# Moving the four mLSTM heads of a two-block network into the stream of the input projections

## Chip, cores and metric

The kernel runs on one core of a Trainium2 chip. The metric is the device time of one execution in microseconds (us); lower is better. Engines are called by the profile's names: PE is TensorE, DVE is VectorE, ACT is ScalarE, POOL is GpSimd, SP is SyncE (here only a DMA queue).

## What is computed

Two network blocks run one after the other on 512 tokens of width 1024, all in float32. The change lies in the second block, in its mixer, of which this is the part that matters:

```python
proj = h @ w_in + b_in
xm, om, ip, fp, us, ga, gb = jnp.split(proj, IN_SPLITS, axis=-1)
xc = jax.nn.silu(_causal_dwconv(xm, w_mlstm_conv, b_mlstm_conv)).reshape(Bsz, S, MLSTM_HEADS, MLSTM_VDIM)
q = jnp.einsum('bshc,hcd->bhsd', xc, w_mlstm_q)
k = jnp.einsum('bshc,hcd->bhsd', xc, w_mlstm_k)
v = xm.reshape(Bsz, S, MLSTM_HEADS, MLSTM_VDIM).transpose(0, 2, 1, 3)
hm = _mlstm_chunkwise(q, k, v, ip.transpose(0, 2, 1), fp.transpose(0, 2, 1))
hm = _standardize(hm).transpose(0, 2, 1, 3).reshape(Bsz, S, MLSTM_WIDTH).astype(h.dtype)
y_a = (hm * mlstm_norm_gain * jax.nn.sigmoid(om)) @ w_mlstm_down
ys = jax.nn.gelu(_s5_ssm(us, ...))
val, gate = jnp.split(ys @ w_s5_glu, 2, axis=-1)
y_b = val * jax.nn.sigmoid(gate)
y = jax.nn.sigmoid(ga) * y_a + jax.nn.sigmoid(gb) * y_b
```

xm, om, ga and gb are each 1024 wide, so eight chunks of 128 columns each. A head has 256 columns of xm, keys and queries of 128, values of 256. The kernel computes the recurrence of a head as one masked score matrix over all 512 tokens, with a denominator per token.

## The kernel before

**Weights.** All weights of products pass as 113 tiles of 128 x 2048 floats (16 blocks of 128 x 128). SP loads a tile into one of two `raw` buffers once POOL has finished with the tile two earlier; ACT rounds it (`whi`, in `hi_upto`); POOL subtracts to get the remainder (`wlo`, four pieces, each counted on `lo_split`); PE multiplies. A product of a weight block is three matmuls (high x high, high x low, low x high), 128 x 512 each. One projection chunk is 8 blocks, 24 matmuls, half a tile.

**Order.** Each engine runs its own list, written out by hand, and waits on semaphores. Products alternate between two PSUM banks, pool "G": the product after next needs the bank that ACT has to evict first (`take`, then an ACTIVATE). ACT's `take(name)` first calls `hi_upto`, which rounds the tile after the one that `name` ends in, and for that waits until SP has loaded it; only then does ACT evict. There are four banks "T" and two "O" for everything else.

**The stream.** In the list `SPILLED` stand xm0 to xm7, om0 to om7, ga0 to ga7, gb0 to gb7 (k = 0 to 31). PE computes them without a break (`for k, name in enumerate(SPILLED)`), ACT evicts each with its bias (om, ga, gb through Sigmoid) and sends it to memory (`spill`). Between them stand steps of the S5 branch: `run_inputs`, `run_outputs` on PE; on ACT `runs_out` and `y_back` (8 and 4 DMAs) and the four `gelus`.

**The heads.** After gb7, SP loads XM (two chunks of xm) and SO (two chunks of sigmoid(om)) of a head back from memory. For a head h, in this order of need: DVE `conv` over XM, ACT `silus`, DVE `conv_out` (splits into XCh, XCl), PE `mlstm_qk` (products mq, mk, in the G banks), ACT `head_qk`, PE `mlstm_scores` (four products), DVE `weighted` (scores times decay E, which ACT `head_decay` made with Exp), PE `mlstm_values` (W times V; column 257 of V is ones, for the denominator), DVE `values_out` (statistics; it stops in the middle for ACT's square root), ACT four scaled rows into H, PE `mlstm_back` (transposes H), DVE `head_out`, ACT Bhi, DVE `head_low` (Blo).

**The stage behind.** For n = 0 to 7 PE computes gv, gg (from the S5 branch) and md (from the heads' Bhi, Blo), one tile in all. SP waits for DVE's `heads_done`, then loads GB (the norm's gain and bias), then for each n the gates (ga and gb of that chunk) and one weight tile. DVE combines. I call it the gated stage.

Of the kernel before, what the change touches and what calls it, by code (L numbers as in the profile page):

```python
# [20 lines left out]
ALU = mybir.AluOpType  # L21
# [3 lines left out]
P = 128  # L25
S = 512
NT = S // P
# [27 lines left out]
SPILLED = [f"{nm}{n}" for nm in ("xm", "om", "ga", "gb") for n in range(DC)]  # L55

# [13 lines left out]
def plan_chunks():  # L70
# [5 lines left out]
    ch += [(n, 8) for n in SPILLED]  # L76
    for h in range(ML_H):
        ch += [(f"mq{h}", 2), (f"mk{h}", 2)]
# [80 lines left out]
def build(nc, d, out):  # L159
    ctx = ExitStack()  # L160
    with ctx:
# [146 lines left out]
        YC = at("YC", [P, 4, STEPS, RUN], offC)  # L308
# [16 lines left out]
        XM = [at(f"XM{i}", [P, 2, S + 3], offA + 4160 * i) for i in range(2)]  # L325
        SO = at("SO", [P, 2, 2, S], offA + 8320)
# [4 lines left out]
        cur2 = [offY + 2048]  # L331

        def iny(name, shape):
            n = 4 * int(np.prod(shape[1:]))
            t = at(name, shape, cur2[0])
            cur2[0] += (n + 31) // 32 * 32
            assert cur2[0] <= offY + 16384, name
            return t
        negM = IF
        NBd = iny("NBd", [P, NT, P])  # L340
        H = iny("H", [P, NT, ML_DV])
        E = [rest(f"E{i}", [P, 1280]) for i in range(2)]
        CA = rest("CA", [P, 2, S])
# [72 lines left out]
        def _(pe):  # L416
# [347 lines left out]
            for k, name in enumerate(SPILLED):  # L764
                gemm(name, Ahi, Alo)
                if k == 2:
                    run_inputs()
                if k in (8, 9):
                    run_outputs(k - 8)
                if k == 24:  # L770

                    pe.wait_ge(sem("ifr_ready"), T.due("ifr_ready"))
                    ps, where = bank("T")
                    for x in range(2):
                        for i in range(NT):
                            ins = pe.transpose(ps[:, (x * NT + i) * 4:(x * NT + i) * 4 + 4],
                                               gr[1 - x][0:4, i * P:(i + 1) * P], ident[0:4, 0:4])
                    done(ins, "aec", where)

            def mlstm_values(h):
                pe.wait_ge(*taken(f"v{h}.0"))
                pe.wait_ge(*taken(f"v{h}.1"))
                pe.wait_ge(sem("mw_ready"), T.due("mw_ready", NT))
                for i in range(NT):
                    ps, where = bank("O" if i < 2 else "G")
                    for j in range(i + 1):
                        at_ = [0, 512, 896, 1152][j] + (i - j) * P
                        ins = pe.matmul(ps[:, 0:ML_DV + 1], W[:, at_:at_ + P], V[:, j, :],  # L790
                                        start=(j == 0), stop=(j == i))
                    done(ins, f"mn{h}.{i}", where)

            def mlstm_back(h):
                for i in range(NT):
                    pe.wait_ge(*taken(f"mn{h}.{i}"))
# [25 lines left out]
            pe.wait_ge(sem("negM_ready"), T.due("negM_ready"))  # L822
            mlstm_front(0)
            mlstm_qk(0)
            mlstm_scores(0)
            mlstm_qk(1)
            for h in range(ML_H):
                mlstm_values(h)
                if h < ML_H - 1:
                    mlstm_front(h + 1)  # L830
                    mlstm_scores(h + 1)
                mlstm_back(h)
                if h < ML_H - 2:
                    mlstm_qk(h + 2)


# [26 lines left out]
        def _(act):  # L863
# [303 lines left out]
            def gelus(c):  # L1167

                act.wait_ge(sem(f"yc_in{c}"), 16)
                act.activation(Fb[0][:].rearrange("p (n j) -> p n j", j=STEPS), YC[:, c].rearrange("p j n -> p n j"),  # L1170
# [9 lines left out]

            for k, name in enumerate(SPILLED + [""]):
                if name:
                    ps = take(name)
                    if k >= 3:
                        act.wait_ge(sem(f"spilled{k % 3}"), 16 * (k // 3))
                    kind, n = name[:2], int(name[2:])
                    act.activation(stage[k % 3][:], ps[:], ACT.Identity if kind == "xm" else ACT.Sigmoid,  # L1187
                                          bias=p_(f"b_{kind}", n)).then_inc(taken(name)[0], 1)
                if k:
                    act.wait_ge(*taken(SPILLED[k - 1]))  # L1190
                    act.dma_start(spill[k - 1], stage[(k - 1) % 3][:]).then_inc(sem(f"spilled{(k - 1) % 3}"), 16)

                if k == 5:
                    act.wait_ge(sem("if_d"), A.due("if_d"))
                    act.activation(gr[0][32:36], gr[0][32:36], ACT.Exp, scale=-1.0).then_inc(sem("act_step"), 1)
                    act.wait_ge(sem("act_step"), A.did("act_step"))
                    act.activation(gr[0][32:36], gr[0][32:36], ACT.Ln, bias=1.0).then_inc(sem("if_a"), 1)
                    act.wait_ge(sem("if_a"), A.did("if_a"))
                if k == 13:
# [11 lines left out]
                if k == 0:  # L1211
                    runs_in()
                    toeplitz_in()
# [1298 lines left out]
```

## Time and profile before

| | us |
|---|---|
| median of 3 runs | 1704.12 (1703.9 to 1704.78) |
| the profiled execution, its own time | 1700.81 |
| span of its trace | 1699.0 |
| PE busy | 1517.5 (89%) |
| DVE, ACT, POOL busy | 869.0, 590.4, 639.1 |

The page cuts the span into 40 slices of 42.5 us. PE is at 9 tenths or nearly so in most of them; slices 25 to 27 (about 1020 to 1147 us) show 5, 6 and 6, and there the clock that TensorE was granted falls to 0.6 to 0.7 of full speed. A shorter dip is at slice 31 (about 1275 us), which the change doesn't touch.

### The profile page before, as it was taken

The numbers are of one execution on the slowest core, as the hardware profiler recorded it, in microseconds if no ns is written. First come the engines' busy times: TensorE is split into PE (matmuls) and PEld (weight loads), VectorE is DVE, ScalarE is ACT, GpSimd is POOL, SyncE is SP. The second block draws the span as 40 slices with busy tenths as digits, with TensorE's granted clock in tenths as the row PEclk, the third lists the DMA queues.
The fourth block names the chain that finished last, engine by engine and source line by source line (L and its number), as shares of the span: only waits on it lengthen the run. The fifth ranks groups of instructions, "written<-read, shape, count | busy, mean of one in ns | idle before, by whom it ended". The sixth has DMA issues, their size and how long they took to land. (4 is left out here: it accounts for less than half of the span.)

```text
span 1699.0 us, 19548 instructions
## 1 busy us (share of the span) xinstructions
PE 1517.5 (89%) x7136; PEld 1217.2 (72%) x7136; DVE 869.0 (51%) x1516; ACT 590.4 (35%) x859; POOL 639.1 (38%) x456
## 2 busy tenths in 40 slices
PE   4999889797999999997999995669994999999995
PEld 3778645576888788875788884448883788888884
DVE  4655278626767786597151105645546333333336
ACT  4333277115222121225242633533326322232232
POOL 2334100033646464554342442004551344444441
PEclk9999889898999999997899996779996999999998
DMA  6232100043656454213633533114422223223221
GB/s 271 64 115 75 48 1 2 1 161 142 211 176 210 151 205 156 95 50 118 145 138 81 177 140 110 50 38 149 146 77 74 75 89 110 75 99 103 96 100 50
DMA packets 48183, 185.72 MB, mean 109 GB/s; under 512 B 12960, under 2 KB 14112, under 8 KB 33248
## 3 DMA queue, kind: packets, MB, share of 16 engines
q1 hardware_dynamic: 32544, 169.72, 28.6%
q10 hardware_dynamic: 15552, 14.81, 3.3%
q8 instruction: 57, 0.93, 0.2%
q14 instruction: 30, 0.25, 0.1%
HBM read 169.71 MB, written 12.58 MB: 107 GB/s over the span
## 5 line engine op out<-in xcount | busy, mean ns | idle before, releaser
L1343 POOL TENSOR_TENSOR wlo<-raw,whi 128x512 fp32r<-128x512 f32 x448 | 633.4, 1445 | 1025.6 <-ACT whi L876 1025.5
L445 PE MATMUL bank<-Ahi,whi 128*128 128x512 f32 x1088 | 437.0, 402 | 22.2 <-issue 8.5
L446 PE MATMUL bank<-Alo,whi 128*128 128x512 f32 x1088 | 429.1, 394 | 0.0
L447 PE MATMUL bank<-Ahi,wlo 128*128 128x512 f32 x1088 | 428.6, 394 | 0.0
L876 ACT ACTIVATE whi<-raw 128x2048 fp32r<-128x2048 f32 x113 | 216.4, 1915 | 250.8 <-PE bank L475 217.0
L445 PEld LDWEIGHTS bank<-Ahi,whi 128*128 128x128 f32 x1088 | 207.6, 191 | 70.9 <-issue 17.3
L446 PEld LDWEIGHTS bank<-Alo,whi 128*128 128x128 f32 x1088 | 207.7, 191 | 45.6 <-issue 3.1
L447 PEld LDWEIGHTS bank<-Ahi,wlo 128*128 128x128 f32 x1088 | 207.4, 191 | 44.0
L473 PE MATMUL bank<-whi,Bhi 128*128 128x512 f32 x496 | 195.6, 394 | 5.3 <-POOL wlo L1343 5.3
L474 PE MATMUL bank<-wlo,Bhi 128*128 128x512 f32 x496 | 194.5, 392 | 0.0
L475 PE MATMUL bank<-whi,Blo 128*128 128x512 f32 x496 | 194.4, 392 | 0.0
L473 PEld LDWEIGHTS bank<-whi,Bhi 128*128 128x128 f32 x496 | 94.1, 190 | 26.4 <-POOL wlo L1343 7.0
L474 PEld LDWEIGHTS bank<-wlo,Bhi 128*128 128x128 f32 x496 | 94.2, 190 | 19.4
L475 PEld LDWEIGHTS bank<-whi,Blo 128*128 128x128 f32 x496 | 93.9, 189 | 19.8
L1676 DVE CUSTOM_DVE_ANT_0 junk<-adaw,cB 128x1024 f32<-128x1024 f32 x48 | 80.2, 1672 | 20.6 <-DMA adaw<-in_ada 15.6
L2208 DVE TENSOR_SCALAR FG<-GP,par 128x512 f32<-128x512 f32 x22 | 12.0, 547 | 147.4 <-ACT GP L1324 147.4
L454 PE MATMUL bank<-con,N 128*128 128x128 f32 x128 | 29.3, 390 | 55.2 <-ACT F L916 19.9
L454 PEld LDWEIGHTS bank<-con,N 128*128 128x128 f32 x128 | 21.4, 199 | 62.4 <-issue 44.6
L1085 ACT ACTIVATE G<-bank 128x512 f32<-128x512 f32 x32 | 19.1, 598 | 130.6 <-PE bank L447 130.6
L1885 DVE TENSOR_TENSOR G<-G 128x512 f32<-128x512 f32 x32 | 32.3, 1009 | 62.7 <-ACT G L1085 62.7
L1187 ACT ACTIVATE stage<-bank,par 128x512 f32<-128x512 f32 x32 | 21.9, 687 | 114.9 <-PE bank L447 101.4
L1407 DVE TENSOR_TENSOR X<-X,bank 128x512 f32<-128x512 f32 x40 | 27.5, 687 | 44.5 <-PE bank L475 43.4
(379 smaller groups left out, 1916.3 us busy)
## 6 DMA issues: line engine op xcount, KB each, us to landing
raw<-in_ws SPq DMA_DIRECT2D x113, 1024.0 KB, 5.0
adaw<-in_ada SPq DMA_DIRECT2D x48, 512.0 KB, 4.7
spill<-stage ACTq DMA_DIRECT2D x32, 256.0 KB, 2.0
X<-in_x SPq DMA_DIRECT2D x8, 512.0 KB, 5.5
gates<-spill SPq DMA_DIRECT2D x16, 256.0 KB, 5.3
w1k<-in_w1k SPq DMA_DIRECT2D x1, 2048.0 KB, 15.5
w1v<-in_w1v SPq DMA_DIRECT2D x1, 2048.0 KB, 19.7
XM<-spill SPq DMA_DIRECT2D x8, 256.0 KB, 2.9
```

Of the source, the lines that this page charges most:

```text
L445: pe.matmul(ps[:], wh, hi[:, k], start=(k == 0), stop=False)
L446: pe.matmul(ps[:], wh, lo[:, k], start=False, stop=False)
L447: ins = pe.matmul(ps[:], wl, hi[:, k], start=False, stop=(k == kn - 1))
L454: ins = pe.transpose(ps[0:cols, i * width:i * width + rows], s, ident[0:rows, 0:rows])
L473: pe.matmul(ps[:], h, wh, start=(k == 0), stop=False)
L474: pe.matmul(ps[:], h, wl, start=False, stop=False)
L475: return pe.matmul(ps[:], l, wh, start=False, stop=stop)
L876: act.activation(whi[n % 2][:], raw[n % RAW][:], ACT.Copy).then_inc(sem("hi_split"), 1)
L1343: pool.tensor_tensor(wlo[slot][:, part], raw[slot][:, part], rd(whi[slot][:, part]), ALU.subtract).then_inc(sem("lo_split"), 1)
L1407: tt(x, x, ps[:], ALU.add).then_inc(taken(n)[0], 1)
L1676: dve.tensor_tensor_reduce(junk[:], adaw[t % 3][:], cB[:], 1.0, 0.0, ALU.mult, ALU.add, mod[:, t:t + 1]).then_inc(sem("ada_used"), 1)
L1885: tt(r[:], r[:], r[:], ALU.mult).then_inc(sem("dve_step"), 1)
```

## The change

The heads are no longer a stage of their own: head h starts inside the stream, after product 13, 17, 22 or 26, and its steps stand between the following projections. In the weight tiles mq and mk of the head move with it. To allow this, buffers move: XM, H and CA get space of their own, E and the two SO lie in a region free by then, the S5 result gets a buffer GE in place of F. XM and SO are loaded by ACT's queue instead of SP's, each as soon as its chunks have been spilled. ga and gb are spilled without Sigmoid; ACT applies it to the loaded gates in the gated stage. Value tiles go two to a bank, and the denominators get products of their own, one column each, in one bank. DVE runs the gate rows ahead of `run_states`, and splits the S5 result between the steps of head 0.

```diff
+HEAD_AT = [13, 17, 22, 26]
...
+    for k, n in enumerate(SPILLED):
+        ch.append((n, 8))
+        if k - 1 in HEAD_AT:
+            h = HEAD_AT.index(k - 1)
+            ch += [(f"mq{h}", 2), (f"mk{h}", 2)]
...
+        SO = [at("SO0", [P, 2, S], offB + 8192), at("SO1", [P, 2, S], offY + 10240)]
+        E = [at("E0", [P, 1280], offB + 16384 + 4096), at("E1", [P, 1280], offB + 16384 + 10240)]
...
+                for p in range(2):
+                    ps, where = bank("O")
+                    for i in range(2 * p, 2 * p + 2):
...
+                            ins = pe.matmul(ps[:, i % 2 * ML_DV:(i % 2 + 1) * ML_DV], W[:, at_:at_ + P],
+                                            V[:, j, 0:ML_DV], start=(j == 0), stop=(j == i))
...
+                        ins = pe.matmul(ps[:, i:i + 1], W[:, at_:at_ + P], V[:, j, ML_DV:ML_DV + 1],
+                                        start=(j == 0), stop=(j == i))
...
+                for h, b in enumerate(HEAD_AT):
+                    if k == b + 5:
+                        mlstm_back(h)
+                    if k == b:
+                        mlstm_front(h)
+                    elif k == b + 1:
+                        mlstm_qk(h)
+                    elif k == b + 2:
+                        mlstm_scores(h)
+                    elif k == b + 3:
+                        mlstm_values(h)
...
+                if k == 10:
+                    runs_out()
+                    load_xm(0)
+                    load_xm(1)
+                if k == 13:
+                    y_back()
+                if k == 12:
+                    silus(0)
+                if k in (16, 18):
+                    gelus(k - 16)
+                    gelus(k - 15)
+                for h, b in enumerate(HEAD_AT):
+                    if k == b + 6 or (k == len(SPILLED) and b + 6 >= k):
+                        head_high(h)
+                    if k == b + 1:
+                        head_in(h)
+                        head_qk(h)
+                        head_decay(h)
+                        if h < ML_H - 2:
+                            act.wait_ge(sem("conv_done"), h + 1)
+                            load_xm(h + 2)
+                    if k == b + 2:
+                        load_so(h)
+                    if k == b + 4:
+                        if h < ML_H - 1:
+                            silus(h + 1)
+                        head_rows(h)
...
+                    if x == 2:
+                        act.wait_ge(sem(f"gates_in{n % 3}"), 32 * (n // 3 + 1))
+                        act.activation(gates[:, n % 3], gates[:, n % 3], ACT.Sigmoid).then_inc(sem("gates_ready"), 1)
...
-            tiles(n_s5, n_s5 + 1)
...
-            for h in range(2, ML_H):
-                sp.wait_ge(sem("so_used"), L.due("so_used"))
-                load_so(h)
-                tiles(n_s5 + h - 1, n_s5 + h)
-            n_heads = n_s5 + 3
+            n_heads = n_s5
+            whole_spill()
             sp.wait_ge(sem("heads_done"), L.due("heads_done"))
```

Three places show how instructions move. On PE, before the change, the values of head 0 (W and V) are followed at once by the front of head 1 (the mask row from IF, the transposes of XM), its scores (QK) and the transposes of H:

```order
L447 MATMUL bank<-XCh,wlo_54 128x512
L790 MATMUL bank<-V,W 128x257 x10
L803 MATMUL bank<-IF,con 128x512
L454 MATMUL bank<-con,XM_194 128x128 x8
L819 MATMUL bank<-QK 128x512
L819 MATMUL bank<-QK 128x384
L819 MATMUL bank<-QK 128x256
L819 MATMUL bank<-QK 128x128
L454 MATMUL bank<-con,H 128x128 x8
```

After it, the values and the one-column denominators of head 0 stand on PE between projection ga0 and projection ga1 (products of Ahi, Alo):

```order
L442 MATMUL bank<-Alo,whi_52 128x512
L443 MATMUL bank<-Ahi,wlo_54 128x512
L769 MATMUL bank<-V,W 128x256 x10
L776 MATMUL bank<-V,W 128x1 x10
L441 MATMUL bank<-Ahi,whi_52 128x512
```

A head's other steps stand between projections in the same way. On ACT, before, the square root and the rows H of head 0 come between the decay (E) of head 1 and the queries of head 2:

```order
L1245 ACTIVATE E_204<-NBd,AEC 128x128 x2
L1267 ACT_TABLE_LOAD
L1267 ACTIVATE sd<-sd 128x4
L1275 ACTIVATE H<-bank,nmr,sd 128x256 x4
L1279 ACTIVATE Bhi<-F_75 128x512
L1279 ACTIVATE Bhi<-F_76 128x512
L1252 ACTIVATE QK<-bank 128x512 x2
```

After, from the eviction of ga1 (k = 17) on, ACT does the Silu of head 1 (CA), then the square root and rows of head 0, then evicts ga2, then two Gelus, then the V, queries and keys of head 1:

```order
L1258 ACTIVATE stage_189<-bank,par 128x512
L1262 DMA spill<-stage_188 128x512
L1177 ACT_TABLE_LOAD
L1177 ACTIVATE CA<-CA 128x512 x2
L1214 ACT_TABLE_LOAD
L1214 ACTIVATE sd<-sd 128x4
L1221 ACTIVATE H<-bank,nmr,sd 128x256 x4
L1258 ACTIVATE stage_187<-bank,par 128x512
L1262 DMA spill<-stage_189 128x512
L1171 ACT_TABLE_LOAD
L1171 ACTIVATE GE_172<-YC 128x512
L1171 ACTIVATE GE_173<-YC 128x512
```

So the eviction of the projection ga2 now stands behind the steps of two heads. On SP, before, the last three weight tiles loaded ahead of the wait for `heads_done` are tiles 68, 69 and 70, the tiles of n = 0, 1 and 2; the piece begins at the second last of them:

```order
L2256 DMA raw_50<-in_ws 128x2048 [waits lo_split]
L2332 DMA SO<-spill 128x512 [waits so_used]
L2332 DMA SO<-spill 128x512
L2256 DMA raw_49<-in_ws 128x2048 [waits lo_split]
L2350 DMA GB<-in_ln1g 128x1024 [waits heads_done]
L2350 DMA GB<-in_ln1b 128x1024
L2357 DMA gates<-spill 128x512 x2
L2256 DMA raw_50<-in_ws 128x2048 [waits lo_split]
```

After, the stream's loop ends with tile 68, and the first tile behind the wait is 69, that of n = 1:

```order
L2288 DMA raw_49<-in_ws 128x2048
L2284 REGISTER_ALU
L2284 COMPARE_AND_BRANCH
L2364 DMA GB<-in_ln1g 128x1024 [waits spilled2,heads_done,spilled1,spilled0]
L2364 DMA GB<-in_ln1b 128x1024
L2371 DMA gates<-spill 128x512 x2
L2294 DMA raw_50<-in_ws 128x2048 [waits lo_split]
```

So two tiles that were loaded ahead of the wait are now loaded behind it, and behind GB and the gates of n = 0.

## Rows read from the trace of the kernel before

**Rows 1.** Busy time by stretch: stream, heads. Granted clock, DMA share, GB/s last.
```profile
820.00:1029.10 209.10, 202.02 (x1115) 168.77 (x1114) 39.84 (x51) 80.77 (x78) 83.05 (x64) 0.98 0.44 131
1029.10:1147.50 118.40, 70.50 (x234) 50.67 (x234) 72.59 (x176) 52.43 (x90) 6.14 (x4) 0.70 0.19 67
```

**Rows 2.** Timeline of PE in the heads: start, us, form, [idle before <-releaser].
```profile
1063.40 4.51 PE L790 MATMUL bank<-V,W 128*128 128x257 f32 x20
1067.84 1.12 PE L803 MATMUL bank<-IF,con 4*128 4x512 f32 x2
1068.89 1.10 PE L454 MATMUL bank<-con,XM 128*128 128x128 f32 x8
1069.83 1.02 PE L819 MATMUL bank<-QK 128*128 128x512 f32 x2
...
1145.58 1.94 PE L454 MATMUL bank<-con,H 128*128 128x128 f32 x8 [5.25 <-ACT H L1275]
1147.17 0.78 PE L445 MATMUL bank<-YShi,whi 128*128 128x512 f32 x1
```

**Rows 3.** Timeline of ACT at the stream's end: evictions of gb6, gb7.
```profile
1023.82 0.69 ACT L1187 ACTIVATE stage<-bank,par 128x512 f32<-128x512 f32 x1 [2.95 <-PE bank L447]
1029.26 0.69 ACT L1187 ACTIVATE stage<-bank,par 128x512 f32<-128x512 f32 x1 [4.75 <-PE bank L447]
```

**Rows 4.** Timeline of PE in the stream: first S5 products of `run_outputs`.
```profile
884.04 3.68 PE L744 MATMUL bank<-UG,TOEG 128*128 128x64 f32 x32
```

**Rows 5.** Timeline of ACT in a head: V, Silu, square root, rows H.
```profile
1092.83 1.09 ACT L1232 ACTIVATE V<-bank 128x512 f32<-128x512 f32 x2 [6.57 <-PE bank L454]
1093.93 1.28 ACT L1176 ACT_TABLE_LOAD   x1
1095.22 1.29 ACT L1176 ACTIVATE CA<-CA 128x512 f32<-128x512 f32 x2
...
1100.63 1.28 ACT L1267 ACT_TABLE_LOAD   x1
...
1102.89 1.93 ACT L1275 ACTIVATE H<-bank,nmr,sd 128x256 f32<-128x256 f32 x4 [0.76 <-ACT sd L1267]
```

**Rows 6.** Stream: ACT's issue of 8 DMAs, a Gelu; DVE's convolution of a head.
```profile
918.22 6.84 ACTq L1158 DMA_DIRECT2D y_runs<-YG  x8
954.26 1.13 ACT L1170 ACTIVATE F<-YC 128x512 f32<-128x512 f32 x1
1036.61 4.80 DVE L1942 SCALAR_TENSOR_TENSOR CA<-XM,par,CA 128x512 f32<-128x512 f32 x6
```

**Rows 7.** Timeline of PE in the stream around one idle place.
```profile
928.56 0.47 PE L445 MATMUL bank<-Ahi,whi 128*128 128x512 f32 x1 [2.25 <-POOL wlo L1343]
...
929.86 0.63 PE L447 MATMUL bank<-Ahi,wlo 128*128 128x512 f32 x1
...
932.42 0.63 PE L447 MATMUL bank<-Ahi,wlo 128*128 128x512 f32 x1
```

**Rows 8.** Behind the heads: SP's issues, ACT's rounding of a tile.
```profile
1150.19 0.33 SPq L2350 DMA_DIRECT2D GB<-in_ln1g  x1
1151.04 0.91 SPq L2357 DMA_DIRECT2D gates<-spill  x2
1149.26 1.91 ACT L876 ACTIVATE whi<-raw 128x2048 fp32r<-128x2048 f32 x1
```

**Rows 9.** DMA issues on the page: size, median us to landing.
```profile
raw<-in_ws SPq DMA_DIRECT2D x113, 1024.0 KB, 5.0
gates<-spill SPq DMA_DIRECT2D x16, 256.0 KB, 5.3
XM<-spill SPq DMA_DIRECT2D x8, 256.0 KB, 2.9
```

**Rows 10.** DVE in the gated stage: one form without POOL and with it.
```profile
1162.61 0.69 DVE L2145 TENSOR_TENSOR G<-G,gates 128x512 f32<-128x512 f32 x1
1163.34 1.66 DVE L2147 TENSOR_TENSOR Y<-Y,G 128x512 f32<-128x512 f32 x1
```

More of the change, by code:

```diff
@@ L307, in build @@
         UG = at("UG", [P, S5_G, RUN], offC)
-        YC = at("YC", [P, 4, STEPS, RUN], offC)
+        YC = at("YC", [P, 4, STEPS, RUN], offB)
+        GE = [at(f"GE{i}", [P, S], offB + 12288 + 2048 * i) for i in range(2)]
         zz = [at(f"zz{i}", [P, S5_PAIRS // 2, RUN], offC + 8192 + 2048 * i) for i in range(4)]
@@ L324, in build @@
         cur[0] = offU
-        XM = [at(f"XM{i}", [P, 2, S + 3], offA + 4160 * i) for i in range(2)]
-        SO = at("SO", [P, 2, 2, S], offA + 8320)
+        XM = [rest(f"XM{i}", [P, 2, S + 3]) for i in range(2)]
         XCh, XCl = rest("XCh", [P, 2, S], F32R), rest("XCl", [P, 2, S], F32R)
@@ L330, in build @@
         W = rest("W", [P, 1280])
[L331 to L338, printed above, removed]
+        CA = rest("CA", [P, 2, S])
+        H = rest("H", [P, NT, ML_DV])
         negM = IF
[L340 to L343, printed above, removed]
+        NBd = at("NBd", [P, NT, P], offY + 2048)
+        SO = [at("SO0", [P, 2, S], offB + 8192), at("SO1", [P, 2, S], offY + 10240)]
+        E = [at("E0", [P, 1280], offB + 16384 + 4096), at("E1", [P, 1280], offB + 16384 + 10240)]
         cur[0] = offU
@@ L763, in _ @@
             product["pad1"] = product["if"]
[L764 to L778, printed above, removed]
             def mlstm_values(h):
@@ L820, in mlstm_scores @@
                                    start=True, stop=True), f"ms{h}.{j}", where)
[L822 to L834, printed above, removed]
+            for k, name in enumerate(SPILLED):
+                gemm(name, Ahi, Alo)
+                if k == 2:
+                    run_inputs()
+                if k in (8, 9):
+                    run_outputs(k - 8)
+                if k == 6:
+                    pe.wait_ge(sem("ifr_ready"), T.due("ifr_ready"))
+                    ps, where = bank("T")
+                    for x in range(2):
+                        for i in range(NT):
+                            ins = pe.transpose(ps[:, (x * NT + i) * 4:(x * NT + i) * 4 + 4],
+                                               gr[1 - x][0:4, i * P:(i + 1) * P], ident[0:4, 0:4])
+                    done(ins, "aec", where)
+                    pe.wait_ge(sem("negM_ready"), T.due("negM_ready"))
+                for h, b in enumerate(HEAD_AT):
[9 more added lines that the diff above has]
+                        mlstm_values(h)
             pe.wait_ge(sem("ys_ready"), T.due("ys_ready", 4))
@@ L1280, in _, with spilled, load_xm, load_so @@
                     act.wait_ge(sem("hf_hi"), A.did("hf_hi"))
-                if h < ML_H - 2:
-                    head_qk(h + 2)
+            def spilled(q):
+                act.wait_ge(sem(f"spilled{q % 3}"), 16 * (q // 3 + 1))
+            def load_xm(h):
+                for c in range(2):
+                    q = SPILLED.index(f"xm{2 * h + c}")
+                    spilled(q)
+                    act.dma_start(XM[h % 2][:, c, 3:3 + S], spill[q]).then_inc(sem(f"xm_in{h % 2}"), 16)
+            def load_so(h):
+                if h >= 2:
+                    act.wait_ge(sem("so_used"), h - 1)
+                for c in range(2):
+                    q = SPILLED.index(f"om{2 * h + c}")
+                    spilled(q)
+                    act.dma_start(SO[h % 2][:, c], spill[q]).then_inc(sem(f"so_in{h % 2}"), 16)
@@ L2011, in run_states @@
                 dve.wait_ge(*step())
-            gate_rows(1)
+            for part in (1, 2, 3):
+                gate_rows(part)
             dve.wait_ge(sem("u_out"), v.due("u_out", 64))
```

195 lines of the change are left out of this document (82 added, 113 removed).

## The prediction

> **What bounds the kernel now.** I read the page's slices first: PE is the engine that is nearly always busy, and the only long dip that the change touches is the stage of the heads. The windows show it against the stream before it [rows 1]: in the stream PE is busy 202.02 of 209.10 us at a granted clock of 0.98; in the heads it is busy 70.50 of 118.40 us at 0.70. So PE there loses twice: it waits for ACT and DVE, step by step, and much of what it does it does at the lower of the clock's two levels. The timeline says who it waits for: before the transposes of H it stood 5.25 us for ACT's rows H [rows 2]. The stage lasts, for PE, from gb7's end (ACT evicts it at 1029.26 [rows 3], PE goes on at about 1029.2) to the first product of the gated stage at 1147.17 [rows 2]: **118.0 us**.
>
> **What the change takes away and what comes back.** The stage as such goes: −118.0. PE's own work in it doesn't; it stands between projections now, where PE is at full clock.
>
> *PE's work per head, at full clock.* Values: 1063.40 to 1067.84, 4.44 (256 columns instead of 257: the same). Mask row: 1.05, to 1068.89. V's transposes: 0.94, to 1069.83; those of H are the same eight, so 0.94 (their 1.94 is at the lower clock). Scores: the widest took 1.02 for 512 columns, with its end; four of them have 1280 columns, about 2.3 [all rows 2]. Queries and keys are 12 matmuls; a projection is 24 and takes 5.44 [rows 3], so 2.72. New are the denominators: ten products of one column, so little more than weight loads. The nearest row is a product of 64 columns: 32 matmul records in 3.68 us, 0.115 each [rows 4]; ten products are 20 records (as the values' x20 shows), 2.3. Bounds: 1.1, if one column costs half as much as 64, and 4.4, the values' own time. I take 2.3. Sum 4.44 + 1.05 + 0.94 + 0.94 + 2.3 + 2.72 + 2.3 = 14.7, for four heads **+58.8**.
>
> *Waits in the stream.* PE waits where ACT's list is longer than a projection's 5.44 us.
>
> (a) Rows H. They are made after projection b + 4, and PE wants them after b + 5. ACT in between: eviction 0.69 [rows 3], table load 1.28, two Silus 1.29, then from the load for the square root to the end of H 1100.63 to 1104.82, 4.2 [rows 5]: 7.5 against 5.44, so PE waits 2.1. It is so for heads 0, 1 and 2; head 3 has no Silu behind it, 4.9, and doesn't wait. For head 0 the front of head 1 gives PE 2.0 more to do first, but ACT's list there has also the rounding of a tile (1.91, [rows 8]) that can't begin before ga1 is done, since ga1 itself ends the older tile; so 2.1 again. Together 6.3.
>
> (b) Queries and keys. The next projection needs mq's bank. ACT first evicts projection b + 1 (0.69), copies V (1.09 [rows 5]) and evicts mq (0.69 by the same form): 2.5, less than PE's 2.72, so nothing for a head alone. But other steps stand ahead of it: in head 1 two Gelus (1.28 + 2 × 1.13 = 3.5, [rows 6] and [rows 5]), of which about 2.5 shows after the part that PE waits for H anyway; in head 2 the two Bhi of head 1, 1.2. In head 0 ACT is late from far ahead. Counted from the end of om2, ACT has to pass an eviction 0.69, four copies about 1.9 (as H's four [rows 5]), 8 DMA issues 6.84 [rows 6], then waits for XM, 2.9 to land [rows 9], and DVE's convolution, six of its eight steps 4.80 [rows 6] and so about 6; then Silu 1.29, an eviction with a table load 2.0, four DMA issues at the burst's 0.85 each 3.4, a rounding 1.91 [rows 8] and the eviction of om6 0.69: 27.6. PE in that time has four projections, 1.1 of (c), head 0's front 2.0 and mq 1.4: 26.3. It waits 1.3 there, and the queue V, mq behind it costs about 1 more; I take 2.4 (bounds 0 and the whole burst, 6.8). Together 6.1.
>
> (c) The same burst of DMAs delays the eviction of om3, 1.1.
>
> Waits **+13.5**. Not counted: three products that lie behind DVE's later start of the S5 states (the gate rows come first, and I count some 1.5 us of slack); the Sigmoid over 8 pairs of gates on ACT, about 1.1 each by the Silu's row, covered by md's 5.44 of PE work; if that cover were gone, 9 us.
>
> *Clock.* Soon after a wait of 2.25 us PE ran at the lower of its two levels (1.2 instead of 2.4 GHz): seven matmuls of 0.63 us each, of which the first and the last stand in [rows 7], start 0.43 apart (929.86 to 932.42 in six steps), where a projection's 24 in 5.44 are 0.23 apart. With the ones half in it, eight times 0.2, about 1.7 lost. I count four places of waits over 2 us together: **+6.8** (bounds 0 and twice that).
>
> *Hand-off to the gated stage.* This is where the change adds a wait. Let E be the end of gb7. PE transposes H to E + 0.9 and does gv0 and gg0 to E + 6.4. Before, it was 4.6 us from the first of those transposes to SP's first DMA behind `heads_done` (1145.58 to 1150.19 [rows 2, 8]); at full clock 4.2. Now tile 69 stands behind that wait, and ACT's `take` of gv0 calls for it before it evicts gv0, whose bank md0 needs. GB and the gates of n = 0 (1.5 MB) go first: the gates were issued at 1151.04 to 1151.95 and take 5.3, so they land some 6.4 after GB's issue [rows 8, 9]. Tile 69 (1 MB, 5.0 alone [rows 9]) lands 9.8 after GB's issue if the queue drains on at the same pace (1.5 MB in 5.3, so 3.5 for 1 MB); bounds 6.8 (issued 1.8 after GB, no queueing) and 11.4 (wholly behind). So E + 14.0, rounded (1.91 [rows 8]) by E + 15.9, gv0 evicted by E + 16.6, and md0 starts 10.2 after PE was free for it: **+10.2** (7.2 to 11.8). Behind this wait stand ACT's evictions of gg0 and md0 and POOL's remainder of tile 69; none is later than PE for gv1. PE starts md0 at the lower clock, but before it started gv0 so (0.78 [rows 2]); these cancel. From n = 1 on tiles are called one to two products ahead and I see no wait.
>
> *What goes from the stream.* The wait of 2.25 us and its 1.7 of low clock, both due to the same DMA burst one product later: **−3.9**.
>
> **Sum.** −118.0 + 58.8 + 13.5 + 6.8 + 10.2 − 3.9 = −32.6. The profiled execution took 1700.81, so 1668.2; the median of the runs is 3.3 above it, and I forecast **1671**.
>
> **A rule against it.** A load of ACT's tables (Exp, Silu, Sqrt, Gelu, Sigmoid follow each other all through the heads) took 1.28 us; it began 0.01 after the work ahead of it ended and the Silu began 0.01 after it [rows 5]. The Trainium skill, page ScalarE: Activation LUTs, section What ACT_TABLE_LOAD costs, gives about 1283 ns for the load and about 1380 ns of draining beside it for every switch. By the page the seven loads on the waits (a) and (b) would be 1.38 dearer each, an estimate of 9.7 us more, and the sum −22.9. The rows show no drain, so the sum goes by 1.28.
>
> **Rivals.**
>
> *The heads vanish more cleanly.* For it: PE's short waits need not lower the clock (only one place in the stream shows that they do), ACT may catch up where PE runs slow, and the denominators may cost 1.1 each. Then −6.8, −6.3 or so of waits, −4.8: about −50, 1654. Against it: (a) is a plain chain of rows.
>
> *DVE is slowed by POOL.* The heads ran with POOL nearly idle (6.14 of 118.40 us), in the stream it works 40% of the time [rows 1]. One form of DVE took 0.69 alone and 1.66 while POOL ran [rows 10]. The skill's page SBUF — State Buffer, section SBUF: two separate sides, says that DVE with two inputs in SBUF and GpSimd exclude each other for a whole instruction; the trace agrees, 1.66 against 0.69. If every link of DVE that PE or ACT waits for is stretched so (splits before the queries, F, Blo, the convolution of head 0), some 3 to 4 us per head: +14, **1685**. Against it: most of DVE's steps have a projection or more of slack, and POOL rests half of each tile's time.
>
> *Slower than before.* PE meets ACT or DVE at five points of each head (bank of mq, scores, values, rows H, bank after). If it waited at all twenty, 2.25 us and 1.7 of low clock each as in [rows 7], that is 79 in place of the 20.3 counted: +26, **1730**. From 2.6 us per point on it decides. For it: each engine's list is strict, so one late step delays all behind it. Against: outside (a) and (b) ACT's lists are shorter than 5.44, so lateness is worked off in one or two projections.
>
> That the change doesn't do what it says is no case: the order on the engines shows it done.
>
> **Chances and range.** Forecast as summed, within some 10 us: 0.52. Cleaner: 0.22. DVE slowed: 0.18. Slower: 0.06; the rest, 0.02, near the old time. A measurement of this kernel tells about 0.2% (3.4 us) from no change. The cleaner case and DVE's stand to either side, so the range goes to both: **1653 to 1689**; the forecast's own is 1661 to 1681. Faster 0.93, same 0.01, slower 0.06.
>
> **What would show it.** In the new trace: PE's time from om2 to gb7 longer by some 75 us; waits of about 2 us ahead of H's transposes for heads 0 to 2, released by ACT, and none for head 3; one-column products of about 0.115 per record; a wait of some 10 us between gg0 and md0 that leads back through ACT's rounding to the DMA of tile 69; a clock near 1.0 in the stream with a few short falls. I am wrong if PE waits at most steps, if the clock in the stream is below 0.85, or if the hand-off's wait isn't there.

## The result and the profile after

The changed kernel takes 1688.93 us (median of 4 runs, 1687.56 to 1690.77), the kernel before beside it 1704.45 (4 runs, 1703.90 to 1705.44): a ratio of 0.9917 (0.9901 to 0.9932), faster by 15.5 us of the medians. The forecast was 33 us faster. The direction held, the size did not.

The profiled execution took 1688.34 us, with a span of 1686.4 and a granted clock of 0.937. Most of the missing time is seen between two evictions of ACT's that stood 12.9 us apart before and stand further apart now. Timeline of ACT in the kernel before, evictions of om0, om1 and om2:

```profile
884.24 0.69 ACT L1187 ACTIVATE stage<-bank,par 128x512 f32<-128x512 f32 x1 [2.91 <-PE bank L447]
897.14 0.69 ACT L1187 ACTIVATE stage<-bank,par 128x512 f32<-128x512 f32 x1 [12.21 <-PE bank L447]
910.04 0.69 ACT L1187 ACTIVATE stage<-bank,par 128x512 f32<-128x512 f32 x1 [10.41 <-PE bank L447]
```

The same three in the changed kernel, and that of gb7 (the stream's last, [rows 3] before):

```profile
885.81 0.69 ACT L1258 ACTIVATE stage<-bank,par 128x512 f32<-128x512 f32 x1 [1.65 <-PE bank L443]
912.50 0.69 ACT L1258 ACTIVATE stage<-bank,par 128x512 f32<-128x512 f32 x1 [25.92 <-PE bank L443]
925.40 0.69 ACT L1258 ACTIVATE stage<-bank,par 128x512 f32<-128x512 f32 x1 [10.41 <-PE bank L443]
...
1121.07 0.69 ACT L1258 ACTIVATE stage<-bank,par 128x512 f32<-128x512 f32 x1 [0.54 <-PE bank L443]
```

From om0 to om1 it is 26.69 us in place of 12.90; from om1 to om2 12.90 in both. PE's timeline, changed kernel, says why. The rows answer to [rows 4] (first row) and to [rows 2]:

```profile
891.30 7.06 PE L740 MATMUL bank<-UG,TOEG 128*128 128x64 f32 x32 [5.53 <-issue]
898.29 0.69 PE L745 MATMUL bank<-xs_re,cout_re 64*128 64x64 f32 x4
...
904.75 0.64 PE L745 MATMUL bank<-xs_im,cout_im 64*128 64x64 f32 x4
905.31 0.79 PE L441 MATMUL bank<-Ahi,whi 128*128 128x512 f32 x1
...
970.39 4.49 PE L769 MATMUL bank<-V,W 128*128 128x256 f32 x20
974.72 2.29 PE L776 MATMUL bank<-V,W 128*128 128x1 f32 x20
...
992.12 1.06 PE L450 MATMUL bank<-con,H 128*128 128x128 f32 x8 [1.98 <-ACT H L1221]
...
1120.87 1.03 PE L450 MATMUL bank<-con,H 128*128 128x128 f32 x8
1137.84 0.77 PE L441 MATMUL bank<-Bhi,whi 128*128 128x512 f32 x1 [10.43 <-issue]
```

PE stands 5.53 us ahead of `run_outputs` ("issue": the releaser isn't shown; L740 waits for DVE's `xs_ready`), and then the same 32 records take 7.06 us where they took 3.68. The rest is as the prediction lists it: denominators 2.29, two us ahead of H's transposes in head 0, nothing in head 3 (1120.87), ten ahead of md0. All waits of PE of 0.8 us and more from 820 to 1260 (us in total, times, longest):

```profile
PE bank L441 <- issue: 10.4, 1, 10.4
PE bank L450 <- ACT H L1221: 6.2, 3, 2.2
PE bank L740 <- issue: 5.5, 1, 5.5
PE bank L441 <- ACT stage L1258: 3.2, 2, 2.3
PE bank L723 <- DMA UG<-u_runs: 3.0, 1, 3.0
PE bank L441 <- DVE XCl L2075: 1.6, 1, 1.6
PE bank L441 <- ACT QK L1209: 0.8, 1, 0.8
```

Cutting both profiled executions at the same events gives the account. Mix is the token product behind the gated stage; its first product on PE stands at 1239.63 before and at 1225.64 after.

| from, to | before | after | change | predicted |
|---|---|---|---|---|
| start, om0 evicted | 884.24 | 885.81 | +1.6 | 0 |
| om0, om1, om2 | 25.80 | 39.59 | **+13.8** | **0** |
| om2, gb7 | 119.22 | 195.67 | +76.5 | +75.2 |
| gb7, mix | 210.37 | 104.57 | −105.8 | −107.8 |
| mix, end of span | 459.4 | 460.8 | +1.4 | 0 |
| sum | 1699.0 | 1686.4 | −12.6 | −32.6 |

(Predicted: 58.8 + 13.5 + 6.8 − 3.9 in the third row, −118.0 + 10.2 in the fourth.) The profiled execution of before lay 3.6 below its median and that of after 0.6, so 12.5 of the profiles are the 15.5 of the medians. Single executions differ ahead of all this: the stream's first eviction, xm0's, which no edit of an experiment precedes, stands at 830.07 (kernel before) to 838.47 (experiment 3) in the traces used here. So traces are compared below by stretches from om0 on, not by their spans.

Why were the run states late? Timeline of DVE, before, first and last of the 28 instructions of `run_states`, with one sum between:

```profile
848.36 0.69 DVE L1987 TENSOR_TENSOR zz<-bank,ctab 128x512 f32<-128x512 f32 x1 [21.57 <-PE bank L727]
...
852.36 0.68 DVE L1994 TENSOR_TENSOR zz<-zz,zz 128x512 f32<-128x512 f32 x1
...
870.95 0.68 DVE L2010 TENSOR_TENSOR xs_im<-zz,zz 128x504 f32<-128x504 f32 x1
```

And in the changed kernel: gate rows (851.14 to 860.45), run states:

```profile
851.14 0.68 DVE L1996 TENSOR_TENSOR F<-F,gr 4x512 f32<-4x512 f32 x1 [21.92 <-ACT gr L1271]
...
860.04 0.41 DVE L2010 TENSOR_SCALAR IF<-IF 4x512 f32<-4x512 f32 x1
...
860.67 0.69 DVE L2021 TENSOR_TENSOR zz<-bank,ctab 128x512 f32<-128x512 f32 x1
...
864.48 1.77 DVE L2028 TENSOR_TENSOR zz<-zz,zz 128x512 f32<-128x512 f32 x1
...
876.57 0.69 DVE L2025 TENSOR_TENSOR zz<-bank,stab 128x512 f32<-128x512 f32 x1
...
884.73 1.77 DVE L2038 TENSOR_TENSOR zz<-zz,stab 128x512 f32<-128x512 f32 x1
...
890.47 0.67 DVE L2044 TENSOR_TENSOR xs_im<-zz,zz 128x504 f32<-128x504 f32 x1
```

Two things make 871.6 into 891.1: the states begin later, and they take 30.5 us in place of 23.3, some instructions 1.77 in place of 0.68 (the sum above: 864.48 against 852.36). At those times POOL is splitting (timeline of POOL, changed kernel):

```profile
862.71 6.86 POOL L1377 TENSOR_TENSOR wlo<-raw,whi 128x512 fp32r<-128x512 f32 x4 [3.24 <-ACT whi L875]
875.03 5.95 POOL L1377 TENSOR_TENSOR wlo<-raw,whi 128x512 fp32r<-128x512 f32 x4 [5.46 <-ACT whi L875]
882.94 6.34 POOL L1377 TENSOR_TENSOR wlo<-raw,whi 128x512 fp32r<-128x512 f32 x4 [1.96 <-ACT whi L875]
```

### The profile page after: what moved, and what is told of

Same layout as the page of the kernel before. It is cut to its first block and busy times, and to the rows that moved or that the text cites. A ratio compares the mean times of both kernels' runs of the same rounds, so it can differ in the third digit from the quotient of the medians.

```text
span 1686.4 us, 19684 instructions
## 1 busy us (share of the span) xinstructions
PE 1530.0 (91%) x7216; PEld 1230.0 (73%) x7216; DVE 881.4 (52%) x1492; ACT 592.8 (35%) x864; POOL 645.8 (38%) x456
## 5 line engine op out<-in xcount | busy, mean ns | idle before, releaser
L1377 POOL TENSOR_TENSOR wlo<-raw,whi 128x512 fp32r<-128x512 f32 x448 | 640.1, 1460 | 1006.3 <-ACT whi L875 1006.3
L1919 DVE TENSOR_TENSOR G<-G 128x512 f32<-128x512 f32 x32 | 32.6, 1018 | 62.2 <-ACT G L1084 62.2
```

Source lines behind the costliest of these rows:

```text
L1377: pool.tensor_tensor(wlo[slot][:, part], raw[slot][:, part], rd(whi[slot][:, part]), ALU.subtract).then_inc(sem("lo_split"), 1)
L1919: tt(r[:], r[:], r[:], ALU.mult).then_inc(sem("dve_step"), 1)
```

## Theories and experiments

Theory A: the miss is this one place. DVE's gate rows ahead of the run states make PE wait, and the wait puts PE on the lower clock for the narrow products behind it; the low clock costs more than the wait. Theory B: the states are late whatever DVE's order, since POOL slows DVE. Theory C: the narrow products bring the clock down by themselves. Theory D: the loss is in proportion to the lateness. Every time below is a median, with the ratio to runs of the kernel before on the same chip (0.9917 for the changed kernel).

**1. Gate rows 2 and 3 behind the states again.**

```diff
-            for part in (1, 2, 3):
+            for part in (1,):
                 gate_rows(part)
...
             dve.sem_inc(sem("xs_ready"), 1)
+            for part in (2, 3,):
+                gate_rows(part)
```

ACT's steps on these rows move with them, two from positions 2 and 3 of the stream to 9 and 10 and the copy of AEC from 8 to 13, and PE's transposes of the rows from 6 to 11.

> The changed kernel with the gate rows 2 and 3 of VectorE moved back behind the S5 run states, as they were in the kernel before (ScalarE's two steps on them move to positions 9 and 10 of the stream, the transposes of the rows to 11). Theory A: the miss is one place, the wait of the first run outputs for the run states (5.5 us) and the low clock that follows it (7.06 us for the products of one half in place of 3.68, and the next projection at half speed), 13.8 us in all between the evictions of om0 and om1; all of it goes, no wait ahead of the run outputs, the two evictions 12.9 us apart again in place of 26.7, the granted clock there near 1.0, and the time is 1675 (1673 to 1678). Theory B: the states are late since VectorE runs slower beside GpSimd's splits, whatever its order: the states still end after om0, some 3 us of wait stay with the low clock behind it, and no more than 3 us are gained: 1686 to 1689. Theory C: the narrow products of the run outputs pull the clock down by themselves in the new order: the 5.5 us go, the slow products stay, 1683.

1676.27 us, 0.9829 (0.9816 to 0.9841). A: 12.7 us of the medians come back. PE goes from om0 to `run_outputs` without a wait, the 32 records take 3.68, and the granted clock from 888 to 909 (third number from the end) is 1.00 where it was 0.51. Windows of this run:

```profile
888.00:909.00 21.00, 21.00 (x209) 19.20 (x209) 6.06 (x8) 3.23 (x3) 7.57 (x5) 1.00 0.21 67
```

But B has a part too. DVE's first and last instruction of the states in this run:

```profile
850.92 0.69 DVE L2021 TENSOR_TENSOR zz<-bank,ctab 128x512 f32<-128x512 f32 x1 [21.00 <-PE bank L723]
...
883.25 1.77 DVE L2044 TENSOR_TENSOR xs_im<-zz,zz 128x504 f32<-128x504 f32 x1
```

34.1 us, longer than ever; they end at 885.0 and PE's first product behind them starts at 885.41. So it only just fits. And something is given back: PE now waits 5.0 us for the eviction of om3 in place of 2.3. That is the edit's own doing and not that of the earlier states. ACT's Exp on the gate rows now stands between om2's eviction and the burst of stores:

```profile
912.12 1.28 ACT L1279 ACT_TABLE_LOAD   x1
913.41 0.63 ACT L1279 ACTIVATE gr<-gr 4x512 f32<-4x512 f32 x1
...
926.07 1.28 ACT L1258 ACT_TABLE_LOAD   x1 [9.92 <-issue]
```

Together 3.2 us; from om2 to om3 it is 15.95 in place of 12.41. In experiment 5, where the states are early too and ACT's list is as changed, it is 12.33 and the wait is 2.2.

**2. Only gate rows 3 behind the states.** The same edit with part 2 left ahead.

> As the run before, but of the gate rows only part 3 (6.1 us of VectorE in the changed kernel) goes behind the run states; part 2 stays ahead. It takes about as much from VectorE's queue as the wait was long (5.5 us). Theory A: the wait is gone or under 0.5 us, and the low clock, which hangs on the wait, goes with it: the whole 13.8 us, 1675 (1673 to 1679). Theory D: the loss goes with the delay of the states evenly, without a step: between a third and a half of it comes back, 1682 to 1684. Theory C: 5.5 us alone, 1683.

1680.02 us, but spread from 1675.08 to 1688.05; 0.9849 (0.9827 to 0.9872). The median lies between the ranges of A and D and tells neither from the other; the trace does. The profiled execution (1684.20) was one in which the states still came 1.43 us late. PE's timeline there, and the windows, of the whole stretch and then of three single us in it:

```profile
888.78 5.60 PE L740 MATMUL bank<-UG,TOEG 128*128 128x64 f32 x32 [1.43 <-issue]
```

```profile
888.00:909.00 21.00, 20.22 (x129) 18.72 (x129) 5.41 (x5) 0.73 (x3) 3.42 (x3) 0.67 0.23 81
...
889.00:890.00 1.00, 1.00 (x11) 1.00 (x11) 1.00 (x1) 0.00 (x0) 1.00 (x2) 1.00 0.60 234
890.00:891.00 1.00, 1.00 (x9) 1.00 (x8) 0.96 (x2) 0.00 (x0) 1.00 (x1) 0.69 0.13 51
891.00:892.00 1.00, 1.00 (x6) 1.00 (x6) 1.00 (x1) 0.00 (x0) 0.42 (x1) 0.50 0.00 0
```

om0 and om1 are evicted at 887.39 and 908.35, 20.96 apart: 8.1 too many, of which 1.4 is the wait and 6.6 the clock. In proportion to the wait it would have been 3.6 (13.8 × 1.43 / 5.53). So in this trace D falls: a quarter of the wait brings most of the clock's loss. The clock didn't fall in the wait here: the first products behind it still ran at the upper level, and it fell some 1.6 us after PE had gone on, among the narrow ones. The other five executions have no trace, so which of them waited isn't seen.

**3. Dummy work in the wait.** 24 products of full width, read by nobody, ahead of the wait in `run_outputs`.

```diff
+                two = [bank("T") for _ in range(2)]
+                if half == 0:
+                    for m in range(24):
+                        pe.matmul(two[0][0][:], Ahi[:, 0, 0:P], Ahi[:, m % 8], start=True, stop=True)
                     pe.wait_ge(sem("xs_ready"), T.due("xs_ready"))
-                two = [bank("T") for _ in range(2)]
```

> The changed kernel, VectorE's order as changed; TensorE does 24 more products of full width (some 5.5 us by 24 x .227) into a bank that the run outputs then overwrite, ahead of its wait for the run states: the wait of 5.5 us is filled with work that nothing reads. Theory A in its second half (the low clock behind the wait comes from the wait, and is worth more than the wait): the clock stays near 1.0 through the run outputs, these take 3.7 us in place of 7.06, om0 and om1 are evicted 18 to 19 us apart in place of 26.7, and the time falls by about 8 although work was added: 1679 to 1682. Theory C (the narrow products of the run outputs pull the clock down by themselves): the clock falls behind the filling too, nothing gained: 1688 to 1690. If the filling only adds (the wait is not on the path): 1694.

1681.44 us (1677.88 to 1684.36), 0.9861 (0.9844 to 0.9877): PE does 5.6 us more and the kernel is 7.5 faster. PE's timeline and windows:

```profile
892.16 5.60 PE L735 MATMUL bank<-Ahi 128*128 128x512 f32 x24
897.88 3.79 PE L743 MATMUL bank<-UG,TOEG 128*128 128x64 f32 x32
```

```profile
888.00:909.00 21.00, 20.88 (x156) 18.08 (x155) 9.67 (x8) 3.47 (x4) 6.42 (x4) 1.00 0.35 121
```

DVE's order is as changed and the states come late as before; only PE isn't idle. The narrow products run at the upper level after that, so C falls. om0 to om1 is 18.75: of the loss of 13.8, 5.9 stay with the filling and 7.9, the clock's, go.

**4. The gate rows first in the kernel before.** The one edit of DVE's order, with ACT's three steps on the rows at positions 1, 2 and 3, in the old surroundings.

> The kernel before with one thing of the change alone: VectorE does the gate rows 2 and 3 ahead of the run states (ScalarE's three steps on them at positions 1, 2 and 3 of the stream); heads, buffers and banks as before. Theory A: the same wait ahead of the run outputs and the same low clock behind it as in the changed kernel, 11 to 15 us: 1704.5 becomes 1716 to 1719, and the evictions of om0 and om1 stand 24 to 28 us apart in place of 12.9. Theory B (the states are late only in the new surroundings): within 3 us of 1704.5. Theory C as A, since the run outputs are there too.

1715.97 us (1715.05 to 1717.22), 1.0059 (1.0046 to 1.0072): 10 to 11 slower than the kernel before. The wait is there (PE's waits; L744 is `run_outputs` in this file):

```profile
PE bank L744 <- issue: 6.4, 1, 6.4
```

om0 and om1 are 27.22 apart (885.74, 912.96), 14.3 more than before. Moving the heads has no part in it. That this is more than the 10 of the medians is a matter of the executions that were profiled: their spans differ by 16.4 (1715.4 and 1699.0), 1.5 of it ahead of om0, 14.3 here and 0.6 behind, so nothing comes back later.

**5. POOL's part left out.** For tiles 54 to 57 POOL computes only 32 of each 512 columns of the low parts; three of them fell into the states.

```diff
-            low_parts(0, NTILES - NTILES % 2)
+            low_parts(0, 54)
+            for t in range(54, 58):
...
+                    part = slice(512 * q, 512 * q + 32)
```

> The changed kernel, gate rows ahead of the run states as changed, but GpSimd's splits of the four weight tiles that fall into the time of the gate rows and run states (16 pieces, 25.6 us of GpSimd) are cut to a sixteenth of their columns; the rest of these tiles' low parts is left out of the computation. It asks what of the lateness is VectorE's own queue and what is GpSimd beside it. Theory: half of it is GpSimd. The run states took 30.5 us in the changed kernel and 23.3 before, the same instructions; by their shortest rows they are some 20.6, and the gate rows 2.4 shorter, so they end at 878 to 880 and not 891, ahead of om0's end at 885: no wait, no low clock, 1674 to 1677, though VectorE's order is as changed. Rival: the stretched instructions are slow for another reason (their operands, the scans): the states still take 28 us or more, the wait is 3 to 6 us, 1686 to 1690.

1676.36 us (1672.79 to 1684.86), 0.9843 (0.9817 to 0.9868), no wait ahead of `run_outputs`, though DVE's order is as changed. The gate rows still met a full split, one tile earlier, and weren't the 2.4 us shorter that had been expected. DVE's states:

```profile
863.67 0.69 DVE L2028 TENSOR_TENSOR zz<-bank,ctab 128x512 f32<-128x512 f32 x1
...
866.94 0.74 DVE L2035 TENSOR_TENSOR zz<-zz,zz 128x512 f32<-128x512 f32 x1
...
883.82 0.68 DVE L2051 TENSOR_TENSOR xs_im<-zz,zz 128x504 f32<-128x504 f32 x1
```

20.8 us in place of 30.5; the sum of two buffers takes 0.74 where it took 1.77. So A and B hold together, and neither would do alone. Experiment 1 shows where the states begin without gate rows ahead of them, 850.92, with om0 evicted within 0.2 us of the changed kernel's. Free states would end 20.8 later, at 871.7, and PE asked at 885.8: 14 us of room. The gate rows take 9.75 of it (860.67 − 850.92), POOL 9.7 (30.5 − 20.8). With the first gone (experiment 1) or the second (this one) the wait is gone, and with it the low clock.

**6. The first tile of the gated stage ahead of SP's wait.** First between SP's two waits (behind `whole_spill`), then ahead of both; the edit of the second:

```diff
-            n_heads = n_s5
+            n_heads = n_s5 + 1
+            tiles(n_s5, n_s5 + 1)
             whole_spill()
             sp.wait_ge(sem("heads_done"), L.due("heads_done"))
```

> The changed kernel with the first weight tile of the gated stage loaded by SyncE's queue ahead of its wait for the heads' end; nothing else. The prediction priced the hand-off at 10.2 us of wait between gg0 and md0 because this tile (and its two splits) lie behind the heads' end, the gain and bias rows and the first gates. If that is right, md0 follows gg0 with no wait for the tile, only for the last head's projection parts, and 7 to 10 us go: 1679 to 1682. Rival: the wait is as much for the last head's H (its high and low parts come some 8 us after its H transposes), and no more than 3 us go: 1686 to 1689. The wait and the slow clock ahead of the run outputs stay as they are in both.

> The changed kernel with the first weight tile of the gated stage loaded ahead of both of SyncE's waits, that for the last spilled tiles and that for the heads' end (the run before had it between the two, issued at 1123, and md0 still waited 3.9 us). If the tile is what md0 waited for, as the prediction has it, the wait of 10.4 goes down to 0 to 1 and the time by 9 to 12 (with the short low clock behind the wait): 1677 to 1680. Rival: the second thing md0 needs, the last head's low parts, or the gates of n = 0 that a later eviction waits for, takes its place: 3 to 4 us of wait stay there or at the next projections, 1681 to 1684, as with the tile between the waits.

Between the waits: 1685.76 us (1680.69 to 1686.68), 0.9885 (0.9871 to 0.9900). SP issued the tile at 1123.35, behind the last spills, and md0 still waited 3.92. That execution was the 1680.69; why the other three were 4 to 6 slower isn't seen, as only one has a trace. Ahead of both: 1677.97 (1673.32 to 1680.14), 0.9837 (0.9822 to 0.9853), so 11.0 for the predicted 10.2. SP's issues of the tile and of GB:

```profile
1108.34 0.34 SPq L2294 DMA_DIRECT2D raw<-in_ws  x1
1130.21 0.34 SPq L2365 DMA_DIRECT2D GB<-in_ln1g  x1
```

From 1100 to 1160 PE's waits then come to 0.2 us. The price of the hand-off was right, and so was its cause, the tile: no second wait stood behind it.

**7. H's transposes of heads 0 to 2 one projection later.**

```diff
-                    if k == b + 5:
+                    if k == (b + 6 if h < ML_H - 1 else b + 5):
                         mlstm_back(h)
...
-                    if k == b + 6 or (k == len(SPILLED) and b + 6 >= k):
+                    if k == b + 7 or (k == len(SPILLED) and b + 7 >= k):
                         head_high(h)
```

> The changed kernel with TensorE's H transposes of heads 0 to 2 one projection later (six positions behind the head's start in place of five; the high parts on ScalarE move with them). The prediction has 2.1 us of wait ahead of them for each of these heads (6.2 in the trace after) and a share of the short falls of the clock, 1.7 each. If so, the three waits go and 6 to 11 us with them: 1678 to 1683. Rival: VectorE, which multiplies the transposed H by the output gate in its own order ahead of the next head's weights, now holds these up, so that the values of the next head wait in turn: no gain, 1687 to 1691.

1691.47 us (1686.82 to 1693.90), 0.9921 (0.9904 to 0.9937): nothing gained. The three waits of 2 us are gone, and in their place PE waits at the next head's queries and values:

```profile
PE bank L441 <- DVE XCl L2075: 6.9, 2, 4.7
...
PE bank L769 <- DVEq L2096: 3.1, 1, 3.1
```

In the changed kernel DVE stands 10.80 us for ACT's square root in head 0, then does the last rows, two splits of y and only then XCl of head 1. H's transposes and the queries wait for one chain, and the wait falls to whichever of them comes first. The 3.1 ahead of the values are the rival's: DVE now stands 10.79 us for PE's transposes of H and does two more splits of y before W of the next head.

**8. The edits together, and which of them count.** ACT's eight stores of the runs spread over two positions, with one of the two loads of XM behind them ("stores"), and the gate rows of experiment 1:

> The changed kernel with two edits: gate rows 2 and 3 behind the run states (alone 1676.3) and ScalarE's eight stores of the runs spread over two positions, one load of x behind them. With the rows alone, TensorE waited 5.0 us for om3's eviction, which lay behind these stores (7.0 us of issues) and four loads (2.7); the prediction had 1.1 there. If that is what is left between 1676 and the prediction, the wait goes to 0 to 1 and the time is 1671 to 1673. Rival: the later stores hold up the loads of y and the Gelus or the second load of x holds up head 1, and the 4 us come back there: 1675 to 1678.

1669.74 us (1665.82 to 1672.52), 0.9789 (0.9774 to 0.9805). From 880 to 945 PE doesn't wait at all. All four edits (gate rows, stores, tile, H's transposes), and then without that of experiment 7:

> The edits together: gate rows 2 and 3 behind the run states, the first weight tile of the gated stage ahead of SyncE's two waits, the H transposes of heads 0 to 2 one projection later, and the eight stores of the runs spread over two positions of ScalarE's stream with one of the two loads of x behind them (5.0 us of wait for om3's eviction stood there once the run states were early). If the losses are separate, as theory A and the prediction's list have it: 13 + 10 + 6 to 11 + 3 to 5 less than 1689, 1650 to 1657. Rival: they overlap, or the waits come back at the next position: 1660 to 1668.

> As the run of all four edits (1657.8), without the one that moved the H transposes one projection later: that one alone gave nothing (1691.5 beside 1689), since the queries of the next head then waited 4.7 us for the same chain of VectorE (the last rows, two splits of y, XCl) for which the transposes had waited. If the edit is as worthless in company, the time without it is 1655 to 1659, with three waits of 2 us ahead of H transposes back in the trace. Rival: without the other waits ahead of it, the H transposes' 6 us cost their full price, 1661 to 1666.

1657.80 us (1656.58 to 1660.51), 0.9729 (0.9715 to 0.9744); and 1655.51 (1652.85 to 1658.29), 0.9710 (0.9693 to 0.9728). The losses are separate: tile and stores with gate rows took the ratio down by 0.0080 and 0.0128 alone (0.9837 and 0.9789 from 0.9917) and by 0.0207 together. The edit of experiment 7 gives nothing in company either. Last, XCl of head 1 ahead of the two splits of y:

> As the run before of the three edits, and VectorE splits the convolved x of head 1 ahead of the two splits of y that stood between (2.2 us of VectorE) instead of behind them. If the wait of head 1's queries (1.6 us behind the wait for H of 2.0) is for that, it goes to 0 and the time falls by 1.5 to 3 against the run before, with the clock. Rival: the second pair of Gelus, which waits for these splits, comes later and holds ScalarE's next eviction up: no gain or 1 to 3 more.

1652.82 us (1652.02 to 1661.59), 0.9711 (0.9688 to 0.9735): by the ratio no different from the run before. The wait for XCl (1.0) is gone, and one for ACT's QK of 2.9 stands in its place. PE's waits from 940 to 1170 there:

```profile
PE bank L450 <- ACT H L1224: 6.1, 3, 2.2
PE bank L441 <- ACT QK L1212: 3.6, 2, 2.9
```

The version of gate rows, tile and stores is faster than both kernels: 2.9% below the kernel before by the ratio and 2.0% below the changed one by the medians (1655.5 against 1688.9).

## Why the prediction was wrong, and where it was right

**The step that failed** is the sentence behind the waits: "Not counted: three products that lie behind DVE's later start of the S5 states (the gate rows come first, and I count some 1.5 us of slack)". The slack was the end of the states before, 871.6, against PE's need at 884.04, less the gate rows. It left out two things. The moved states fall on POOL's splits in another phase, and the trace shows the price: 9.7 us over their free length (20.8, experiment 5), where before it had been 2.5 (23.3 − 20.8). And the low clock behind a wait there lasted until the next projection, through nearly all the narrow products of `run_outputs`: 6.6 us for a wait of 1.4, some 8 for one of 5.5, where the prediction had 1.7 for any wait. So a term put at nothing measured 13.8 us. Experiment 1 takes 12.7 of the missing 18 us back; with the stores spread it is 1669.7, where 1671 was forecast. That this comes so near is in part luck, as terms below are off both ways and cancel.

The rival "DVE is slowed by POOL" had the mechanism and a near time (1685), but put it into the heads, 3 to 4 us each; it struck ahead of them, at the one chain whose slack had already been spent. The row that speaks for it is [rows 10], and experiment 5 shows the same as an effect. The rule that the rival cites from the Trainium skill (page SBUF — State Buffer, section SBUF: two separate sides: DVE with two inputs in SBUF and GpSimd exclude each other for a whole instruction) agrees with it: 1.77 against 0.74 for a sum of two buffers of SBUF, while the products that read a PSUM bank kept their 0.69 beside a running POOL (876.57, POOL from 875.03 to 880.98).

**The terms that held.** PE's work per head: denominators 2.29 (predicted 2.3, bounds 1.1 and 4.4), values 4.33 (4.44), mask row 1.05, scores 2.32 (2.3). Rows H (a): 6.2 in heads 0 to 2 (6.3), none in head 3. The hand-off: 10.4 (10.2); by experiment 6, 11.0. No wait from n = 1 on. The stretch from om2 to gb7 is longer by 76.5, told as "some 75".

**Terms that were off.** Queries and keys (b): 3.3 (0.9 for mk0's bank, 1.6, 0.8), for 6.1. The burst of stores (c): 2.3, for 1.1. The four loads of XM behind the stores make the wait: ACT's eviction 0.69, copies 2.05, stores 6.83, these loads 2.69 and the next eviction 0.69 are 13.0, against PE's two projections, 10.9. Spreading the stores was worth 6.5 us (1676.27 to 1669.74), clock included, but of the 5.0 us of wait that it took away 2.7 had come with experiment 1. The clock from om2 to gb7, by difference (76.5 − 58.8 − 11.8 of waits + 3.9): some 10, for 6.8; the granted clock there was 0.94, and 0.99 before. Between them these come to 1.4 (−2.8, +1.2, +3.0).

**The rule against it.** The Trainium skill, page ScalarE: Activation LUTs, section What ACT_TABLE_LOAD costs, has a drain of some 1380 ns beside each load. Two loads stand on ACT's list ahead of each of the three waits for H, that for Silu and that for the square root; by the page these would be some 8.3 longer, an estimate of 14.6 in all. Measured are 6.2, so the price of 1.28 by the row is the right one.

**The other rivals.** Cleaner heads (1654): experiments 7 and 8 show waits that don't vanish; a time near 1654 was reached only by the edits of experiment 8. Slower than before: it asked for waits at all twenty points; the trace has six in the heads.

## What to carry to other kernels

When an edit puts work ahead of a chain whose end has slack, price the chain again at its new time: the same 28 instructions took 20.8, 23.3, 30.5 and 34.1 us here, by what POOL did beside them. When PE waits just before a run of narrow products, count the low clock for that whole run, as it lasted here; 5.6 us of useless products in the wait made this kernel 7.5 us faster. When an experiment moves an engine's steps, look at what they now stand ahead of: experiment 1 took 2.7 us of its own gain away at om3. And when a moved wait comes back elsewhere (experiments 7 and 8), look for the chain that both waits end on before moving anything else.

## What the runs showed of the hardware

In the idle of 5.53 us ahead of `run_outputs` the granted clock fell (0.51 from 888 to 909 in the changed kernel: the lower of the two levels, 1.2 GHz) and stayed so through the 96 narrow records of `run_outputs`, those from 898.29 on in steps of 0.43 where 0.22 is their pace at the upper level (901.87, 902.09, 902.32 in experiment 3). It rose in the next projection, which began at 905.31, and was 1.00 again from 909 on. After an idle of 1.43 us (experiment 2) it was still 1.00 from 889 to 890, fell among the narrow records between 890 and 891, and was 0.50 from there to 901, where the next projection begins. Behind the idle of 2.31 us at 938.55 in the changed kernel, where products of 512 columns follow, seven steps of 0.43 came in place of 0.23 (939.14 to 942.12), as in [rows 7]. After 24 wide products in the same place the same narrow ones ran at the upper level throughout (1.00, experiment 3), as they did without a wait (experiments 1 and 5). Whether 1.43 us of idle ahead of wide products would have brought the clock down too, no run here shows.

A product of one column cost 0.115 us per record (2.29 for 20), as one of 64 columns did [rows 4].
